# A third block of adaptive weights moved from the matmul engine to VectorE in the first layer's input projection

## The chip, the cores and the metric

The kernel runs on one core of one Trainium2 chip. The time is device microseconds (us) of that core for one execution of the whole program. A profiled execution also has a span, which is the time inside it that the trace covers. The core has five engines with queues of their own: PE (TensorE, matmuls), DVE (VectorE), ACT (ScalarE), POOL (GpSimd) and SP (SyncE, which here only issues DMAs). They wait for each other on semaphores.

## What is computed

Two transformer blocks in a row. The first has two layers over 256 tokens `x` and 256 context tokens `ctx`, width 1024. What matters here is the adaptive modulation: three vectors (`c`, `c_ctx`, and `c_2` of the second block) go through SiLU and are multiplied by the large matrices `w_ada` (1024 x 6144 for each layer), and the product gives shifts, scales and gates.

```python
sc, scc = jax.nn.silu(c), jax.nn.silu(c_ctx)
for i in range(DEPTH):                                   # DEPTH = 2
    mod_x = (sc @ w_ada[i] + b_ada[i])[:, None, :]
    mod_c = scc @ w_ada[i] + b_ada[i]
    sh1, sc1, ga1, sh2, sc2, ga2 = jnp.split(mod_x, 6, axis=-1)
    csh1, csc1, cga1, csh2, csc2, cga2 = jnp.split(mod_c, 6, axis=-1)
    hx = rms_norm(x, g_mix[i]) * (1.0 + sc1) + sh1
    hc = rms_norm(ctx, g_mix[i]) * (1.0 + csc1) + csh1
    zx, zc = hx @ w_in[i], hc @ w_in[i]                  # the input projection
    ...                                                  # attention, pooling and Fourier mixing -> mx, mc
    x = x + ga1 * (mx @ w_out[i])
    fx = rms_norm(x, g_ffn[i]) * (1.0 + sc2) + sh2
    x = x + ga2 * swiglu(fx, w_gate_up[i], w_down[i])
    ...                                                  # ctx likewise, in the first layer only
```

The second block (another attention, an mLSTM, 32 experts) follows. The change doesn't touch it.

## The kernel before

Everything is written out by hand: each engine has a list of instructions in a fixed order, and semaphores tie the lists together. Nothing is moved by a scheduler.

**Weights** come through a ring of ten buffers of 1 MiB in SBUF, `R[0]` to `R[9]`. `Ring.plan` hands out the buffers in turn and skips those that are held. SP issues the loads in the order of planning, and before each load it waits until the buffer's last user is done (`load.used`). One load that waits thus holds back all loads planned after it. In listings the buffers are called R_54 (buffer 0) to R_63 (buffer 9).

**A matrix tile** takes 128 output columns. The weights are split into a high part (ACT, line 1029, into `WH`) and a low part (DVE, line 1039, into `WL`), each of which has two rooms in turn. PE multiplies the high part with both halves of the activations (lines 1071 and 1072, 16 matmuls) and then the low part (line 1079, 8 matmuls). The input projection of a layer has ten tiles. Tiles 0 to 3 are done together (lines 1116 to 1122), tiles 4 to 9 one after another. Tiles 4 and 5 share one load, as do 6 and 7, and 8 and 9. Between the tiles stands the small work that prepares attention: `pe_in_mid` and `pe_in_end` say what PE does inside and behind tile j, `act_in_end` and `dve_in_end` what ACT and DVE do.

**Adaptive weights** are cut into nine blocks b of 1024 x 2048, eight loads of 1 MiB each (b = 0, 1, 2 are the first layer, 3, 4, 5 the second, 6, 7, 8 the second block). There are two ways to multiply one:
- On PE (`pe_ada`, line 670): for each load four matmuls of 32 x 512. These run as fillers; `FILLS` says behind which tile of the first input projection which of them stand, numbered a = 8 to 15 for block 1 and 16 to 23 for block 2.
- On DVE (`dve_weigh`, lines 688 and 692): each of the eight row groups is scaled by its entry of the vector and added up, one instruction of 128 x 2048 for each load and vector. When all eight are done, PE adds up the 128 partitions with four matmuls for each vector against columns of ones, `ER` (`pe_weighed`). This is how blocks 5, 6 and 7 are done, in the feed-forward part of the first layer.

Either way the product is copied by ACT (`act_ada`, line 726), transposed on PE (`pe_ada_turn`, line 742) and added to the bias by DVE (`dve_ada`, line 751). Blocks take these steps in the order of `TURNS`. Block 1 is turned behind tile 6, block 2 in attention.

Of the kernel before, what the change touches and what calls it, by code (L numbers as in the profile page):

```python
# [157 lines left out]
def block_program(nc, A):  # L158
# [535 lines left out]

    def pool_sum_columns(e):

        e.wait_ge(s_mx, MIXED[0])
        e.memset(ER[:, :, :], 0.0).then_inc(s_er, 1)
        e.wait_ge(s_er, 1)
        for v in range(3):  # L700
            e.memset(ER[:, v, v:v + 1], 1.0).then_inc(s_er, 1)

    def pe_weighed(e, b):
        e.wait_ge(s_er, 4)
        e.wait_ge(s_adv, weighed[b, 7][1])
        e.wait_ge(s_at, TURNS.index(b))
        vectors = VECTORS_OF[b]
        for x, v in enumerate(vectors):
            for g in range(4):
                last = e.matmul(PS[6][32 * g:32 * g + 32, :], ER[:, v, :], weighed_sums(b)[x][:, 512 * g:512 * g + 512], start=(x == 0),  # L710
                                stop=(x == len(vectors) - 1))
            last.then_inc(s_amm, 1)
# [726 lines left out]
    def act_in_end(e, i, j):  # L1439
# [2108 lines left out]
```

## Time and profile before

| | us |
|---|---|
| median of three runs | 1547.45 (1545.1 to 1549.38) |
| the profiled execution, its own time | 1549.82 |
| its span | 1546.8 |
| PE busy in the span | 1380.0 (89%) |
| DVE busy | 699.0 (45%) |
| ACT busy | 511.6 (33%) |
| POOL busy | 66.1 (4%) |

Times in the rows count from the start of the span. A timeline row gives start, length, engine, line, operation, output <- inputs and the number of instructions; in brackets is how long the engine stood idle before it and what released it. The input projection of the first layer runs from about 35 us to 120 us, and attention follows.

### The profile page before, as it was taken

How to read it: one execution, taken by the hardware profiler on the slowest of the kernel's cores; microseconds unless marked ns; L12 is line 12 of the kernel's file. 1: busy time of each engine (PE TensorE's matmuls, PEld its weight loads, DVE VectorE, ACT ScalarE, POOL GpSimd, SP SyncE). 2: the span in 40 equal slices, each digit the busy share in tenths (PEclk: the TensorE clock that was granted, in tenths of full speed). 3: DMA queues.
4: the chain of work that ended last, by engine and by line, in shares of the span. 5: the costliest groups of instructions: out<-in, count | busy, mean ns of one | idle time of the engine just before them, and what ended most of it. 6: DMA issues, size and time to landing. Idle time of an engine off the chain costs nothing.

```text
span 1546.8 us, 24550 instructions
## 1 busy us (share of the span) xinstructions
PE 1380.0 (89%) x10275; PEld 1041.1 (67%) x10275; DVE 699.0 (45%) x1272; ACT 511.6 (33%) x946; POOL 66.1 (4%) x74
## 2 busy tenths in 40 slices
PE   6999999999999999999999999999987766767665
PEld 3765668887878787757999989899753333333332
DVE  4336545675545344676656567676421101011011
ACT  4426433222222323555444444565410101100001
POOL 1040010000000010201000000000000000000000
PEclk9999999999999999999999999999998868878787
DMA  8990417545854433706665358347899999999995
GB/s 337 412 299 1 158 61 256 188 134 200 294 183 132 146 130 107 232 20 244 224 224 176 114 197 290 105 137 279 362 425 427 425 426 425 426 426 427 426 426 248
DMA packets 159931, 392.39 MB, mean 254 GB/s; under 512 B 11573, under 2 KB 124745, under 8 KB 126026
## 3 DMA queue, kind: packets, MB, share of 16 engines
q1 hardware_dynamic: 159242, 389.34, 66.3%
q8 instruction: 83, 1.36, 0.3%
q10 hardware_dynamic: 576, 1.44, 0.2%
q14 instruction: 30, 0.25, 0.0%
HBM read 389.71 MB, written 1.05 MB: 253 GB/s over the span
## 4 chain that ended last, share of the span: by engine, by line
PE 65%; DMA 24%; ACT 4%; DVE 4%; issue 2%; SPq 1%; DVEq 0%; ACTq 0%
DMA R<-in_w_dram 22%; PE ps L1071 15%; PE ps L1072 15%; PE ps L1079 15%; PE ps L3121 3%; PE ps L1122 2%; PE ps L670 2%; PE ps L1116 2%; PE ps L1117 2%; DMA R<-in_w_ada_dram 2%; PE ps L1572 1%; PE ps L1549 1%; PE ps L3171 1%; PE ps L1517 1%; PE ps L1636 1%
## 5 line engine op out<-in xcount | busy, mean ns | idle before, releaser
L1039 DVE TENSOR_TENSOR WL<-R,WH 128x1024 fp32r<-128x1024 f32 (+1 forms) x201 | 225.1, 1136 | 163.8 <-ACT WH L1029 163.8
L3121 PE MATMUL ps<-R,XG 128*32 128x256 f32 x2048 | 177.6, 509 | 115.2 <-DMA R<-in_w_dram 109.6
L1071 PE MATMUL ps<-HH,WH 128*128 128x256 f32 (+2 forms) x872 | 272.9, 333 | 0.0
L1072 PE MATMUL ps<-HL,WH 128*128 128x256 f32 (+2 forms) x872 | 269.9, 331 | 0.0
L1029 ACT ACTIVATE WH<-R 128x1024 fp32r<-128x1024 f32 (+1 forms) x201 | 189.9, 961 | 139.3 <-PE ps L1079 105.5
L3121 PEld LDWEIGHTS ps<-R,XG 128*32 128x32 f32 x2048 | 87.9, 140 | 198.1 <-issue 182.2
L1071 PEld LDWEIGHTS ps<-HH,WH 128*128 128x128 f32 (+1 forms) x872 | 164.6, 189 | 25.5 <-issue 8.6
L1072 PEld LDWEIGHTS ps<-HL,WH 128*128 128x128 f32 (+1 forms) x872 | 164.0, 188 | 16.5
L1079 PE MATMUL ps<-HH,WL 128*128 128x256 f32 (+2 forms) x872 | 164.9, 331 | 0.0
L1071 PE MATMUL ps<-GH,WH 128*128 128x512 f32 (+1 forms) x480 | 154.2, 340 | 1.3 <-ACT WH L1029 1.3
L1072 PE MATMUL ps<-GL,WH 128*128 128x512 f32 (+1 forms) x480 | 153.4, 339 | 0.0
L1079 PEld LDWEIGHTS ps<-HH,WL 128*128 128x128 f32 (+1 forms) x872 | 133.8, 187 | 17.8 <-issue 1.1
L3160 DVE TENSOR_TENSOR HT<-ps,SIL 128x128 f32<-128x128 f32 x32 | 9.3, 292 | 299.8 <-ACT SIL L3154 299.8
L3130 ACT ACTIVATE U<-ps 128x256 f32<-128x256 f32 x32 | 19.8, 618 | 334.6 <-PE ps L3121 334.6
L1071 PEld LDWEIGHTS ps<-GH,WH 128*128 128x128 f32 x480 | 90.3, 188 | 14.2 <-issue 3.5
L1072 PEld LDWEIGHTS ps<-GL,WH 128*128 128x128 f32 x480 | 90.2, 188 | 10.8
L1079 PE MATMUL ps<-GH,WL 128*128 128x512 f32 (+1 forms) x480 | 93.4, 340 | 0.0
L1079 PEld LDWEIGHTS ps<-GH,WL 128*128 128x128 f32 x480 | 75.7, 188 | 11.0
L1176 DVE SCALAR_TENSOR_TENSOR XT<-ps,MOD,XT 128x256 f32<-128x256 f32 x80 | 36.3, 480 | 92.4 <-PE ps L1079 92.3
L1854 ACT ACTIVATE GH<-TMP 128x512 fp32r<-128x512 f32 (+1 forms) x44 | 23.1, 525 | 138.7 <-DVE TMP L1864 138.7
L3171 PE MATMUL ps<-R,HT 128*32 128x256 f32 x1024 | 63.6, 390 | 3.1 <-DVE HT L3160 3.1
L692 DVE SCALAR_TENSOR_TENSOR R<-R,SC,R 128x2048 f32<-128x2048 f32 x28 | 65.1, 2346 | 0.0
(509 smaller groups left out, 1723.2 us busy)
## 6 DMA issues: line engine op xcount, KB each, us to landing
R<-in_w_dram SPq DMA_DIRECT2D x192, 1024.0 KB, 26.7
R<-in_w_ada_dram SPq DMA_DIRECT2D x72, 1024.0 KB, 7.9
R<-in_w_gate_up_dram SPq DMA_DIRECT2D x40, 1024.0 KB, 6.5
R<-in_w_in_dram SPq DMA_DIRECT2D x20, 1024.0 KB, 8.0
R<-in_w_down_dram SPq DMA_DIRECT2D x16, 768.0 KB, 4.5
R<-in_w_down_dram SPq DMA_DIRECT2D x16, 640.0 KB, 4.2
R<-in_w_in_dram SPq DMA_DIRECT2D x8, 512.0 KB, 7.5
R<-in_w_out_dram SPq DMA_DIRECT2D x16, 256.0 KB, 8.3
```

Of the source, the lines that this page charges most:

```text
L670: last = e.matmul(PS[6][32 * g:32 * g + 32, :], SC[:, k, :], R[load.slot][:, 512 * g:512 * g + 512], start=(k == 0), stop=(k == 7))
L692: e.scalar_tensor_tensor(sums[x][:, :], R[load.slot][:, :], SC[:, k, v:v + 1], sums[x][:, :], ALU.mult, ALU.add)\
L1029: last = e.activation(H, w, ACT.Copy)
L1039: last = e.tensor_tensor(L, w, H.bitcast(F32), ALU.subtract)
L1071: e.matmul(b[0:n, 0:N], H[:, k, 0:n], xh(k, N), start=(begins and k == ks[0]), stop=False)
L1072: e.matmul(b[0:n, 0:N], H[:, k, 0:n], xl(k, N), start=False, stop=False)
L1079: last = e.matmul(b[0:n, 0:N], L[:, k, 0:n], xh(k, N), start=False, stop=(k == K - 1))
L1116: e.matmul(b[:, 0:N], room[t0 + j][0][:, k, :], xh(k, N), start=(k == 0), stop=False)
L1117: e.matmul(b[:, 0:N], room[t0 + j][0][:, k, :], xl(k, N), start=False, stop=False)
L1176: e.scalar_tensor_tensor(XT[:, j, sl], bank_of(t)[:, sl], MOD[:, i, gate + j, col:col + 1], XT[:, j, sl], ALU.mult, ALU.add).then_inc(s_xr, 1)
L3121: mm = e.matmul(PS[4][32 * g:32 * g + 32, 0:256], x[:, 4 * hf + k, :], w[g // 2][:, k, 256 * (g % 2):256 * (g % 2) + 256], start=(hf == 0 ...
L3171: mm = e.matmul(PS[6][32 * g:32 * g + 32, 0:256], HT[b % 2][:, 2 * hf + k, :], w[:, k, 256 * g:256 * g + 256], start=(hf == 0 and k == 0), ...
```

## The change

Block 2 is no longer multiplied on PE, but weighed on DVE with two vectors (`c` and `c_ctx`) while the input projection runs: loads 0 and 1 before tile 4's low part, then one load behind each of the tiles 0, 1, 4, 5, 6 and 7 of the list (`WEIGHED_AT`). Its eight loads take the places in the queue that block 1's had, and block 1's eight loads those of block 2. Block 1's products now stand behind tile 6 (a = 8, 9, 10) and tile 7 (a = 11 to 15), and it is turned behind tile 8. The first buffer for the weighted sums is taken out of the ring until block 2 is added up, and so is the buffer of its load 0. Block 5 is weighed with one vector instead of two. POOL makes a second set of columns of ones, `ER0`, early.

```diff
-ON_PE = (0, 1, 2, 3, 4, 8)
+ON_PE = (0, 1, 3, 4, 8)
-VECTORS_OF = {5: (0, 1), 6: (2,), 7: (2,)}
+VECTORS_OF = {2: (0, 1), 5: (0,), 6: (2,), 7: (2,)}
...
+    SUMS_BEHIND = {2: 16, 5: 24, 6: 24, 7: 24}
...
         plan_tiles(A["w_in"][i], [512, 640], 512)
         plan_queries(A["w_in"][i], 0, N)
-        plan_ada(6 if i else 4)
+        if i:
+            plan_ada(6)
+        else:
+            plan_weighed(2, (0, 4))
         plan_queries(A["w_in"][i], 1, N)
-        plan_ada(more)
+        if i == 0:
+            plan_weighed(2, (4, 6))
         consts.append(const_load("k_mix", K_END))
-        plan_ada(more)
+        if i == 0:
+            plan_weighed(2, (6, 8))
         plan_tiles(A["w_in"][i], [768, 896], N)
...
+        columns = ER0 if b == 2 else ER
...
             if b == 1:
-                e.wait_ge(s_z, 1)
+                e.wait_ge(s_zf, FIRST_COPY[0] + 1)
...
+        if (i, j, r) == (0, 0, 0):
+            e.wait_ge(s_mod, TURNS.index(1) + 1)
...
-    FILLS = {3: (8, 9, 10, 11), 4: (12, 13), 5: (14, 15), 6: (16, 17), 7: (18, 19), 8: (20, 21), 9: (22, 23)}
+    FILLS = {6: (8, 9, 10), 7: (11, 12, 13, 14, 15)}
...
         elif j == 8:
             for h in range(2):
                 pe_turn_queries(e, i, h)
+            if i == 0:
+                pe_ada_turn(e, 1)
+        elif j == 9 and i == 0:
+            pe_weighed(e, 2)
...
             for h in range(2):
                 dve_turn_queries(e, i, h)
+            if i == 0:
+                dve_ada(e, 1)
...
+        if i == 0 and j in WEIGHED_AT:
+            dve_weigh(e, 2, WEIGHED_AT[j])
+
+    WEIGHED_AT = {0: 2, 1: 3, 4: 4, 5: 5, 6: 6, 7: 7}
...
+        if i == 0:
+            for k in range(2):
+                dve_weigh(e, 2, k)
         dve_linear(e, t0, 10, lambda j: dve_in_end(e, i, j), begun=4)
...
             pool_first_norm(e, lambda k: MOD[:, 0, k, 1:2])
+            pool_sum_columns(e, ER0, 0)
             pool_windows(e, 0)
-            pool_sum_columns(e)
+            pool_sum_columns(e, ER, 4)
```

DVE around tiles 7 to 9, before (line 1039 makes the low part `WL` of a tile: 7, 8 and 9 here; line 1390 and on turn the keys, 1238 and 1371 prepare the Fourier weights and the queries):

```order
L1039 TENSOR_TENSOR WL_67<-R_56,WH_65 128x1024 [waits s_wh]
L1390 TENSOR_TENSOR MU_110<-ps,RES 128x256 [waits d_cs,s_rp]
L1391 TENSOR_TENSOR KTr<-KTr,RES 128x256
L1393 TENSOR_TENSOR KTr<-KTr,MU_110 128x256 [waits s_rope]
L751 TENSOR_TENSOR MOD<-ps,VEC 128x48 [waits s_atr]
L1039 TENSOR_TENSOR WL_66<-R_61,WH_64 128x1024 [waits s_wh]
L1238 COPY FW<-ps 128x512 [waits s_fm]
L1371 SCALAR_TENSOR_TENSOR QT<-QT,VEC,ps 128x512 [waits s_hbc] x2
L1039 TENSOR_TENSOR WL_67<-R_61,WH_65 128x1024 [waits s_wh]
```

The same stretch now (line 698 is the weighing, of load 6 from R_55 and load 7 from R_58):

```order
L1039 TENSOR_TENSOR WL_67<-R_59,WH_65 128x1024 [waits s_wh]
L1392 TENSOR_TENSOR MU_111<-ps,RES 128x256 [waits d_cs,s_rp]
L1393 TENSOR_TENSOR KTr<-KTr,RES 128x256
L1395 TENSOR_TENSOR KTr<-KTr,MU_111 128x256 [waits s_rope]
L698 SCALAR_TENSOR_TENSOR R_57<-R_55,SC,R_57 128x2048 [waits s_adv,d_ring1]
L698 SCALAR_TENSOR_TENSOR R_56<-R_55,SC,R_56 128x2048
L1039 TENSOR_TENSOR WL_66<-R_55,WH_64 128x1024 [waits s_wh]
L1238 COPY FW<-ps 128x512 [waits s_fm]
L1373 SCALAR_TENSOR_TENSOR QT<-QT,VEC,ps 128x512 [waits s_hbc] x2
L698 SCALAR_TENSOR_TENSOR R_57<-R_58,SC,R_57 128x2048 [waits s_adv,d_ring4]
L698 SCALAR_TENSOR_TENSOR R_56<-R_58,SC,R_56 128x2048
L1039 TENSOR_TENSOR WL_67<-R_55,WH_65 128x1024 [waits s_wh]
```

Load 6 is weighed ahead of tile 8's low part, and load 7 between it and tile 9's.

PE between the last matmuls of tile 7 and the first of tile 8, before (line 670 is `pe_ada`):

```order
L1079 MATMUL ps<-HH,WL_67 128x512 x8
L1232 MATMUL ps<-WPF,R_63 128x128 x4
L1364 MATMUL ps<-RSQ,HPK 128x512 x2
L670 MATMUL ps<-R_59,SC 32x512 x4
L670 MATMUL ps<-R_60,SC 32x512 x4
L1071 MATMUL ps<-HH,WH_64 128x512
```

And now (line 676 is `pe_ada`, a = 11 to 15 of block 1):

```order
L1079 MATMUL ps<-HH,WL_67 128x512 x8
L1232 MATMUL ps<-WPF,R_54 128x128 x4
L1366 MATMUL ps<-RSQ,HPK 128x512 x2
L676 MATMUL ps<-R_63,SC 32x512 x4
L676 MATMUL ps<-R_58,SC 32x512 x4
L676 MATMUL ps<-R_59,SC 32x512 x4
L676 MATMUL ps<-R_60,SC 32x512 x4
L676 MATMUL ps<-R_61,SC 32x512 x4
L1071 MATMUL ps<-HH,WH_64 128x512
```

Five loads instead of two are multiplied between the two tiles, four of them in buffers 4 to 7 (R_58 to R_61).

SP from the load of tiles 6 and 7 to the first load of `w_out`, before (`s_amm` counts PE's adaptive products, `s_wl` the low parts made, `s_adv` DVE's weighings):

```order
L337 DMA R_56<-in_w_in_dram 128x8x256 [waits s_amm]
L366 DMA R_57<-in_w_ada_dram 128x2048 [waits s_amm]
L366 DMA R_58<-in_w_ada_dram 128x2048 [waits s_amm]
L366 DMA R_59<-in_w_ada_dram 128x2048 [waits s_amm]
L366 DMA R_60<-in_w_ada_dram 128x2048 [waits s_wl]
L337 DMA R_61<-in_w_in_dram 128x8x256 [waits s_amm]
L366 DMA R_62<-in_w_ada_dram 128x2048 [waits s_amm]
L366 DMA R_54<-in_w_ada_dram 128x2048 [waits s_amm]
L366 DMA R_55<-in_w_ada_dram 128x2048 [waits s_amm]
L366 DMA R_56<-in_w_ada_dram 128x2048 [waits s_wl]
L354 DMA R_57<-in_w_out_dram 64x4x256 [waits s_amm]
```

And now, from load 7 of block 2 (R_58) on:

```order
L396 DMA R_58<-in_w_ada_dram 128x2048 [waits s_adv]
L338 DMA R_59<-in_w_in_dram 128x8x256 [waits s_adv]
L367 DMA R_60<-in_w_ada_dram 128x2048 [waits s_adv]
L367 DMA R_61<-in_w_ada_dram 128x2048 [waits s_wl]
L367 DMA R_62<-in_w_ada_dram 128x2048 [waits s_adv]
L367 DMA R_63<-in_w_ada_dram 128x2048 [waits s_adv]
L338 DMA R_55<-in_w_in_dram 128x8x256 [waits s_adv]
L367 DMA R_58<-in_w_ada_dram 128x2048 [waits s_adv]
L367 DMA R_59<-in_w_ada_dram 128x2048 [waits s_wl]
L367 DMA R_60<-in_w_ada_dram 128x2048 [waits s_amm]
L367 DMA R_61<-in_w_ada_dram 128x2048 [waits s_amm]
L355 DMA R_62<-in_w_out_dram 64x4x256 [waits s_amm]
```

Both loads of the projection and four of block 1's loads now wait for a weighing on DVE. The load of tiles 8 and 9 takes the buffer of load 6 (R_55), and the load of a = 12 that of load 7 (R_58).

## Rows read from the trace of the kernel before

**Rows 1.** Windows: PE, PEld, DVE, ACT, POOL busy us (x), PEclk, DMA share, GB/s

```profile
60.00:80.00 20.00, 20.00 (x112) 11.45 (x116) 4.86 (x10) 10.40 (x15) 0.00 (x0) 1.00 1.03 415
80.00:100.00 20.00, 20.00 (x118) 12.26 (x110) 6.35 (x11) 8.52 (x10) 9.64 (x8) 1.00 0.91 315
100.00:120.00 20.00, 20.00 (x104) 12.86 (x100) 8.10 (x16) 1.79 (x3) 6.48 (x5) 1.00 0.71 211
```

**Rows 2.** Timeline of PE, tiles 6 to 9 and first scores

```profile
90.12 0.66 PE L742 MATMUL ps<-RES,AT 128*128 128x128 f32 x4
...
98.26 1.92 PE L670 MATMUL ps<-R,SC 128*32 128x512 f32 x16
100.11 0.50 PE L1071 MATMUL ps<-HH,WH 128*128 128x512 f32 x1
...
108.88 1.92 PE L670 MATMUL ps<-R,SC 128*32 128x512 f32 x16
...
117.39 1.92 PE L670 MATMUL ps<-R,SC 128*32 128x512 f32 x16
...
120.31 1.13 PE L1517 MATMUL ps<-KTr,QT 64*128 64x512 f32 x4
```

**Rows 3.** Timeline of DVE in the input projection

```profile
46.46 2.35 DVE L1039 TENSOR_TENSOR WIL<-R,WIH 128x1024 fp32r<-128x1024 f32 x2
...
60.01 0.47 DVE L601 COPY VEC<-ps 128x304 f32<-128x304 f32 x1 [3.53 <-PE ps L596]
...
97.31 0.69 DVE L1238 COPY FW<-ps 128x512 f32<-128x512 f32 x1 [3.02 <-PE ps L1232]
98.38 1.41 DVE L1371 SCALAR_TENSOR_TENSOR QT<-QT,VEC,ps 128x512 f32<-128x512 f32 x2 [0.38 <-PE ps L1364]
```

**Rows 4.** Windows, the columns of rows 1: from DVE's copy to 90 us

```profile
60.00:90.00 30.00, 30.00 (x170) 17.12 (x170) 7.40 (x14) 14.43 (x20) 1.67 (x2) 1.00 1.02 414
```

**Rows 5.** Weighing: block 5's first pair of adds in the timeline, then line 1039

```profile
277.37 4.61 DVE L692 SCALAR_TENSOR_TENSOR R<-R,SC,R 128x2048 f32<-128x2048 f32 x2
281.90 2.35 DVE L1039 TENSOR_TENSOR WL<-R,WH 128x1024 fp32r<-128x1024 f32 x2
```

**Rows 6.** Issue to landing: two adaptive loads (358:377 us), then four column loads (280:320)

```profile
L395 SPq DMA_DIRECT2D R<-in_w_ada_dram x2: 340/340/341, 374.5 to 376.1; - x2
DMA to landing us min/median/max: 4.9/5.6/6.3
...
L337 SPq DMA_DIRECT2D R<-in_w_gate_up_dram x4: 379/379/379, 284.3 to 316.7; - x4
DMA to landing us min/median/max: 3.7/4.7/5.7
```

**Rows 7.** Timeline of ACT: tile 8's high part

```profile
91.93 1.04 ACT L1029 ACTIVATE WH<-R 128x1024 fp32r<-128x1024 f32 x1
```

**Rows 8.** Timeline: DVE and POOL side by side, DVE alone at 585.76

```profile
576.64 2.78 DVE L1039 TENSOR_TENSOR WL<-R,WH 128x768 fp32r<-128x768 f32 x2
576.80 1.94 POOL L821 TENSOR_TENSOR TMP<-TMP,TMP 128x512 f32<-128x512 f32 x1 [6.47 <-DVE TMP L808]
...
585.76 1.70 DVE L1039 TENSOR_TENSOR WL<-R,WH 128x768 fp32r<-128x768 f32 x2 [2.06 <-ACT WH L1029]
```

**Rows 9.** Timeline of POOL: the window sums behind tile 6

```profile
88.25 1.08 POOL L1285 TENSOR_TENSOR ZS<-ZP 128x535 f32<-128x535 f32 x1 [28.27 <-ACT ZP L1208]
...
91.91 1.30 POOL L1290 TENSOR_TENSOR ZS<-ZS,R 64x512 f32<-64x512 f32 x1
```

**Rows 10.** Windows, the columns of rows 1: the projection's first matmuls

```profile
34.00:36.00 2.00, 0.44 (x2) 0.39 (x3) 1.46 (x2) 1.97 (x4) 2.00 (x3) 1.00 0.09 25
36.00:38.00 2.00, 2.00 (x8) 1.47 (x6) 2.00 (x4) 1.97 (x4) 2.00 (x2) 0.63 0.48 70
38.00:40.00 2.00, 2.00 (x6) 1.51 (x5) 1.42 (x3) 1.94 (x5) 2.00 (x2) 0.51 0.73 299
```

**Rows 11.** The page's chain that ended last, by engine

```profile
PE 65%; DMA 24%; ACT 4%; DVE 4%; issue 2%; SPq 1%; DVEq 0%; ACTq 0%
```

More of the change, by code:

```diff
@@ L199, in block_program @@
     ER = at("ER", [128, 3, 32], F32, oZ + 18 * KB)
+    ER0 = at("ER0", [128, 3, 32], F32, oG + 43 * KB + 256)
     ZT = [at(f"ZT{i}", [128, 512], F32, oG + 2 * KB * i) for i in range(3)]
@@ L369, in ada_rows @@
         return ada_src[b // 3][128 * k:128 * k + 128, 2048 * (b % 3):2048 * (b % 3) + 2048]
-    N_SUMS = sum(len(v) for v in VECTORS_OF.values())
+    SUMS_BEHIND = {2: 16, 5: 24, 6: 24, 7: 24}
     def multiplied(a):
-        return a + 1 + (N_SUMS if a >= 32 else 0)
+        return a + 1 + sum(len(VECTORS_OF[b]) for b, n in SUMS_BEHIND.items() if a >= n)
     def plan_ada(n):
@@ L385, in summed_up @@
     def summed_up(b):
-        return 32 + sum(len(VECTORS_OF[c]) for c in VECTORS_OF if c <= b)
+        return SUMS_BEHIND[b] + sum(len(VECTORS_OF[c]) for c in VECTORS_OF if c <= b)
     def plan_weighed(b, n):
@@ L693, in dve_weigh, with pool_sum_columns @@
                 .then_inc(s_adv, 1)
[L695 to L699, printed above, removed]
+    def pool_sum_columns(e, columns, made):
+        if made:
+            e.wait_ge(s_mx, MIXED[0])
+        e.memset(columns[:, :, :], 0.0).then_inc(s_er, 1)
+        e.wait_ge(s_er, made + 1)
         for v in range(3):
-            e.memset(ER[:, v, v:v + 1], 1.0).then_inc(s_er, 1)
+            e.memset(columns[:, v, v:v + 1], 1.0).then_inc(s_er, 1)
     def pe_weighed(e, b):
-        e.wait_ge(s_er, 4)
+        columns = ER0 if b == 2 else ER
+        e.wait_ge(s_er, 4 if b == 2 else 8)
         e.wait_ge(s_adv, weighed[b, 7][1])
@@ L709, in pe_weighed @@
             for g in range(4):
-                last = e.matmul(PS[6][32 * g:32 * g + 32, :], ER[:, v, :], weighed_sums(b)[x][:, 512 * g:512 * g + 512], start=(x == 0),
+                last = e.matmul(PS[6][32 * g:32 * g + 32, :], columns[:, v, :], weighed_sums(b)[x][:, 512 * g:512 * g + 512], start=(x == 0),
                                 stop=(x == len(vectors) - 1))
@@ L755, in parameters @@
         return max(TURNS.index(b) for b in range(stop)) + 1
-    TURNED_AT = {17: 1}
     def pe_fill(e, a):
         pe_ada(e, a)
-        if a in TURNED_AT:
-            pe_ada_turn(e, TURNED_AT[a])
     def act_fill(e, a):
@@ L766, in act_fill @@
             act_ada(e, ON_PE[a // 8])
-    def dve_fill(e, a):
-        if a in TURNED_AT:
-            dve_ada(e, TURNED_AT[a])
     STREAMS = (1, 2, 2, 1, 1)
@@ L1228, in pe_four_weights @@
         e.wait_ge(s_z, i + 1)
-        e.wait_ge(s_mod, 7 if i else 2)
+        e.wait_ge(s_mod, 7 if i else 1)
         for j in range(2):
@@ L1305, in pool_windows @@
         e.tensor_tensor(streams_in(x1, n), streams_in(B, n), streams_in(x1, n), ALU.subtract).then_inc(s_pm, 1)
-    FILLS = {3: (8, 9, 10, 11), 4: (12, 13), 5: (14, 15), 6: (16, 17), 7: (18, 19), 8: (20, 21), 9: (22, 23)}
+    FILLS = {6: (8, 9, 10), 7: (11, 12, 13, 14, 15)}
     def fills_of(i, j):
-        return {8: (38,), 9: (39,)}.get(j, ()) if i else FILLS.get(j, ())
+        return {8: (30,), 9: (31,)}.get(j, ()) if i else FILLS.get(j, ())
     def head_job(i, q):
@@ L1452, in act_in_end @@
             act_fill(e, a)
+        if j == 9 and i == 0:
+            act_ada(e, 2)
     def dve_in_end(e, i, j):
@@ L1472, in dve_in_end @@
                 dve_turn_queries(e, i, h)
+            if i == 0:
+                dve_ada(e, 1)
         elif j == 9:
             dve_four_rows(e, i, 0, 0)
-        for a in fills_of(i, j):
-            dve_fill(e, a)
         if j == 9 and i == 0:
             dve_four_rows(e, i, 0, 1)
+        if i == 0 and j in WEIGHED_AT:
+            dve_weigh(e, 2, WEIGHED_AT[j])
+    WEIGHED_AT = {0: 2, 1: 3, 4: 4, 5: 5, 6: 6, 7: 7}
     A_LAYER, A_STREAM, A_KEYS = (0, 0, 1), (0, 1, 0), (4, 2, 4)
@@ L1892, in waiting @@
         return lambda k: e.wait_ge(*ready(k))
-    GAP = {1: tuple(range(24, 32)), 2: tuple(range(32, 38)), 3: tuple(range(40, 44)), 4: tuple(range(44, 48))}
+    GAP = {1: tuple(range(16, 24)), 2: tuple(range(24, 30)), 3: tuple(range(32, 36)), 4: tuple(range(36, 40))}
     def pe_layer(e, i):
```

## The prediction

> **What bounds the kernel now.** I read three views in this order. The windows first: in the three stretches of 20 us from 60 to 120 us PE is busy for all 20 us, while DVE works for 5 to 8 us and the DMA engines are full up to about 90 us [rows 1]. So in the input projection PE sets the pace, and the loads are ahead of it. Then PE's timeline, for what the fillers cost there: 16 matmul records, that is two adaptive products, take 98.26 to 100.11, so one product is 0.93 us [rows 2]. Then DVE's timeline, for what stands in its queue between the low parts [rows 3, 4]. What follows the projection (attention, the feed-forward, the second block) hangs on its end: the chain that ended last is 65% PE and 24% DMA, and those DMA parts are the experts' weights at the end, whose stream begins when PE has used up earlier buffers [rows 11]. I take a shift of the first score matmul, 120.31 us now [rows 2], as a shift of the end.
>
> **What is taken from PE.** Eight products leave: 8 x 0.93 = 7.4 us. Adding up block 2's two sums takes eight matmuls, the count of two products, in the place of the fillers at 117.39 us: 1.9 us [rows 2]. Block 5 loses four matmuls, 0.9 us. If nothing waits, PE gains 7.4 - 1.9 + 0.9 = 6.4 us. The eight weighings that block 5 loses stand where PE sets the pace and are counted as nothing. The memsets of `ER0` come when POOL has nothing else, and cost nothing.
>
> **What DVE gets.** A pair of adds, start to the next instruction, takes 277.37 to 281.90, so 4.53 us for a load with two vectors [rows 5]. Loads 0 and 1 fit: DVE is done with the low part of tile 3 at 48.81, two pairs and tile 4's low part take it to at most 59.1, and at 60.01 it starts on the copy for which it waits on PE's transposes anyway [rows 3]. From there it has no time to spare. Up to 90 us it had 7.40 us of its own work, the low parts of tiles 5, 6 and 7 and everything small among it [rows 4]. Five pairs (loads 2 to 6) stand between these, 22.65 us. Load 6 is thus done at 60.0 + 7.4 + 22.7 = 90.1 us at the earliest.
>
> **The chain that this starts.** Load 6 lies in the buffer that the load of tiles 8 and 9 takes, and load 7 in that of a = 12. SP issues in order. So:
> - At 90.1 the load of tiles 8 and 9 may be issued, with an empty queue. Column loads in a thin queue land 3.7 to 5.7 us after issue; I take the median, 4.7 [rows 6].
> - ACT's high part of tile 8 takes 1.04 [rows 7], DVE's low part 1.18, half of 2.35 [rows 5].
> - Still ahead of load 7 in DVE's queue: 0.69 for the Fourier weights and 1.41 for two query heads [rows 3]. Then the pair for load 7, 4.53.
> - Only now may a = 12 be issued. The nearest adaptive loads landed after 4.9 and 6.3, being two in a row; I take 4.9 [rows 6]. The loads a = 13, 14 and 15 stand behind it in SP's queue and land one by one, at 415 GB/s [rows 1] 2.53 us for each MiB: 7.6.
> - PE multiplies a = 15: 0.93. Only then does it come to tile 8, since all five products behind tile 7 stand ahead of it in its queue.
>
> The sum is 90.1 + 4.7 + 2.2 + 2.1 + 4.5 + 4.9 + 7.6 + 0.9 = 117.0, where tile 8 began at 100.11 [rows 2]: 16.9 us late. PE itself gets to a = 12 much sooner. It stood at 98.26 with ten products behind it, and has three now and no turn of block 1: 6.5 + 0.7 us earlier, less a wait of 1 to 2 us for the keys, whose scaling on DVE is now behind load 4. So PE stands idle from about 93.5 us until a = 12 lands, and again between the loads. What was to be hidden on DVE thus comes back through the ring of buffers.
>
> **DVE and POOL side by side.** POOL's window sums start when ACT has copied tile 6, at 88.25 now [rows 9], and eight fillers fewer make that about 82 us. Then they meet loads 5 and 6 on DVE. What two such neighbours do is seen in the feed-forward part [rows 8]: two DVE instructions with both inputs in SBUF took 2.78 us with a POOL addition starting 0.16 us behind them, and 1.70 alone; the POOL instruction took 1.94. POOL waits for the first, gets in between the two, and the second DVE instruction waits for POOL. If the adds of the weighing do the same, each of POOL's first five operations (1.08 to 1.30 each [rows 9], 6.0 together) holds DVE up once. I take 5.5, since not all of them need meet an instruction of DVE. POOL's second seven come with tile 7, whose copy on ACT now stands behind the late high part of tile 8, and so meet load 7: two more stops of 1.1, 2.2 in all. No row shows a weighing beside POOL, so the bounds are 0 and 5 + 2 operations of 1.3, 9.1. I take 7.7, as the nearest rows are of the same kind of access (two tensors in SBUF).
>
> A page of the Trainium skill speaks to this, "SBUF — State Buffer", in "Who interferes with whom": a VectorE instruction with two inputs in SBUF and a GpSimd instruction that reads SBUF exclude each other for a whole instruction, and whichever starts first blocks the other. By that the weighings wait and the sum is the one with 7.7; without it the sum is the one with 0. The trace agrees for plain additions (2.78 against 1.70 us), and no run so far shows it for weighings.
>
> **Behind the stall.** From tile 8's start to the scores it was 20.20 us [rows 2]. Two fillers (108.88) leave, 1.86; block 1's turn comes in, 0.7 (90.12); the sums take the place of the last fillers. After a stretch with PE nearly idle (0.44 us of work in 2) the granted clock was 0.63 and 0.51 over the next 4 us, the lower level, 1.2 GHz, for most of it, which cost some 1.7 us [rows 10]; the same happens here, between 0 and 3.5. So 20.2 - 1.9 + 0.7 + 1.7 = 20.7: 0.5 more.
>
> **Sum.** 16.9 + 7.7 + 0.5 - 0.9 (block 5) = 24.2 us. The profiled execution took 1549.82, which gives 1574.0; it lies 2.4 above the median of the runs, so against the median, 1547.45, it is 1571.6.
>
> **Rivals.**
> - The weighings don't wait for POOL. Then everything else stands and the sum is 16.5: 1564. For it: no row shows such an instruction beside POOL. Against it: the additions beside POOL [rows 8].
> - Faster than before: the loads come in time, and PE gains its 6.4 us: 1541. It decides itself at a = 15: it must have landed when PE gets there, at some 93.5 us, so load 7 would have to be weighed by 93.5 - 4.9 - 7.6 = 81 us. DVE is then at load 5 [rows 4, 5]. It would need weighings of half the length, and block 5's speak against that [rows 5].
> - The stall is shorter: load 6 is weighed earlier than I count, or the loads land sooner, and some 8 us are lost: 1555.
> - The clock stays low through tiles 8 and 9 once PE has idled for 20 us: the two tiles have some 11 us of matmuls, which would take twice as long: about 9 more than counted, 1581. Before, it was back after 4 us [rows 10].
>
> **How the numbers follow.** Forecast 0.62, no waiting for POOL 0.25, faster 0.05, a shorter stall 0.04, low clock 0.04. The time of the likeliest is 1571.6. The range goes down to the case without POOL with the shortest column load and no clock loss, 16.5 - 1.0 - 1.7 = 13.8, so 1561. It goes up by the longer loads (1.0 + 1.4), a larger POOL term (1.4) and the longer clock loss (1.8) to 24.2 + 5.6 = 29.8, so 1577. Of this kernel a measurement can tell about 0.3%, 4.6 us, from no change. Faster by more has the 0.05; within it 0.02 of the shorter stall; the rest is slower, 0.93.
>
> **What would show it.** In the changed kernel PE should have a gap of about 15 to 25 us ahead of tile 8, ended by loads of `w_ada`; the load of tiles 8 and 9 should be issued at 90 to 97 us and that of a = 12 at 104 to 112; DVE should hardly idle from 60 us to the end of load 6; adds next to POOL's window sums should measure over 2.35 us, or POOL's operations be longer. The rest of the trace should be the old one, moved. If PE has no such gap, or what ends it isn't a load behind a weighing, the chain is wrong. If the adds beside POOL have their old length and spacing, the POOL term is.

## The result, and the profile of the changed kernel

The changed kernel takes 1567.56 us (median of four runs, 1566.44 to 1570.94), the kernel before beside it 1547.54. The ratio is 1.0131, with a 95% interval from 1.0117 to 1.0145: 20.0 us slower, forecast were 24.2. The profiled execution took 1570.94 us with a span of 1569.0, which is 21.1 and 22.2 us more than the profiled execution of before.

The windows come first; the columns are those of [rows 1].

```profile
60.00:80.00 20.00, 19.26 (x82) 13.79 (x80) 18.86 (x17) 11.37 (x16) 0.28 (x6) 1.00 0.77 279
80.00:100.00 20.00, 14.46 (x86) 8.31 (x84) 14.09 (x8) 4.99 (x6) 12.01 (x5) 0.90 0.42 143
100.00:120.00 20.00, 4.86 (x24) 0.60 (x24) 8.53 (x6) 1.04 (x2) 12.68 (x7) 0.50 0.50 195
...
96.00:126.00 30.00, 10.08 (x38) 2.75 (x39) 9.24 (x7) 3.08 (x4) 12.68 (x7) 0.50 0.64 218
```

PE, which was busy for all 60 us of these three windows [rows 1], now works for 38.6. DVE has changed from 4.86 to 18.86 us in the first window. The DMA engines, at 0.91 in the second window of [rows 1], are at 0.42 there now: there are free DMA engines and a waiting PE at the same time, so something holds the loads back. The view of waits, for PE from 60 to 140 us (engine and line, what it waited for: us in all, times, longest), has only two lines:

```profile
PE ps L676 <- DMA R<-in_w_ada_dram: 21.5, 4, 19.6
PE ps L1380 <- DVE KTr L1373: 0.7, 1, 0.7
```

The timeline of PE shows where. Line 676 is an adaptive product, line 1071 a tile's first matmul, line 1529 the first scores (1517 in [rows 2]):

```profile
93.39 1.07 PE L676 MATMUL ps<-R,SC 128*32 128x512 f32 x8
114.07 1.94 PE L676 MATMUL ps<-R,SC 128*32 128x512 f32 x8 [19.61 <-DMA R<-in_w_ada_dram]
116.57 1.93 PE L676 MATMUL ps<-R,SC 128*32 128x512 f32 x8 [0.56 <-DMA R<-in_w_ada_dram]
119.01 1.94 PE L676 MATMUL ps<-R,SC 128*32 128x512 f32 x8 [0.51 <-DMA R<-in_w_ada_dram]
121.72 1.93 PE L676 MATMUL ps<-R,SC 128*32 128x512 f32 x8 [0.77 <-DMA R<-in_w_ada_dram]
123.58 0.80 PE L1071 MATMUL ps<-HH,WH 128*128 128x512 f32 x1
...
143.69 1.13 PE L1529 MATMUL ps<-KTr,QT 64*128 64x512 f32 x4
```

The product a = 11 ends at 94.5, and a = 12 has to wait 19.61 us for its load. Tile 8 begins at 123.58 (100.11 in [rows 2]) and the scores at 143.69 (120.31). What held the load back stands on SP (338 is the load of tiles 8 and 9, 367 the four loads from a = 12):

```profile
94.15 0.38 SPq L338 DMA_DIRECT2D R<-in_w_in_dram  x1
109.15 1.99 SPq L367 DMA_DIRECT2D R<-in_w_ada_dram  x4
```

and on DVE, whose line 698 is a weighing pair:

```profile
61.07 0.47 DVE L607 COPY VEC<-ps 128x304 f32<-128x304 f32 x1 [3.55 <-PE ps L602]
...
79.35 4.61 DVE L698 SCALAR_TENSOR_TENSOR R<-R,SC,R 128x2048 f32<-128x2048 f32 x2
83.88 1.22 DVE L1039 TENSOR_TENSOR WL<-R,WH 128x1024 fp32r<-128x1024 f32 x1
85.02 0.41 DVE L1392 TENSOR_TENSOR MU<-ps,RES 128x256 f32<-128x256 f32 x1
85.35 0.96 DVE L1393 TENSOR_TENSOR KTr<-KTr,RES 128x256 f32<-128x256 f32 x1
86.35 1.18 DVE L1395 TENSOR_TENSOR KTr<-KTr,MU 128x256 f32<-128x256 f32 x1
87.45 6.67 DVE L698 SCALAR_TENSOR_TENSOR R<-R,SC,R 128x2048 f32<-128x2048 f32 x2
100.59 1.23 DVE L1039 TENSOR_TENSOR WL<-R,WH 128x1024 fp32r<-128x1024 f32 x1 [6.47 <-ACT WH L1029]
101.73 0.68 DVE L1238 COPY FW<-ps 128x512 f32<-128x512 f32 x1
102.33 1.39 DVE L1373 SCALAR_TENSOR_TENSOR QT<-QT,VEC,ps 128x512 f32<-128x512 f32 x2
103.65 5.48 DVE L698 SCALAR_TENSOR_TENSOR R<-R,SC,R 128x2048 f32<-128x2048 f32 x2
```

The pair for load 6 ends at 94.12 and SP issues the tile load 0.03 us later. The pair for load 7 ends at 109.13 and SP issues a = 12 at 109.15. Each release is a weighing, and each is followed by a full trip from issue to landing: PE gets a = 12 at 114.07, and ACT starts the high part of tile 8 at 99.50.

```profile
99.50 1.06 ACT L1029 ACTIVATE WH<-R 128x1024 fp32r<-128x1024 f32 x1 [12.80 <-DMA R<-in_w_in_dram]
```

**The whole difference lies ahead of the scores.** In the profile of every kernel run here, what follows the first score matmul takes the same within 4 us, so the scores' start can be read as the time, to within those 4 us. Starts and spans in us:

| kernel | copy on DVE (line 601 before) | first scores | span | span less scores |
|---|---|---|---|---|
| before | 60.01 | 120.31 | 1546.8 | 1426.5 |
| after | 61.07 | 143.69 | 1569.0 | 1425.3 |
| e1 | 60.84 | 125.37 | 1549.6 | 1424.2 |
| e2 | 59.92 | 124.73 | 1549.1 | 1424.4 |
| e3 | 59.82 | 135.84 | 1559.0 | 1423.2 |
| e4 | 59.92 | 128.55 | 1551.8 | 1423.3 |
| e6 | 60.03 | 120.31 | 1545.7 | 1425.4 |
| e7 | 59.91 | 125.46 | 1549.8 | 1424.3 |
| v1 | 60.70 | 125.74 | 1551.2 | 1425.5 |
| v2 | 60.69 | 129.33 | 1552.7 | 1423.4 |
| v3 | 59.98 | 118.19 | 1540.9 | 1422.7 |
| v3 again | 60.61 | 118.83 | 1545.1 | 1426.3 |
| v4 | 60.77 | 117.63 | 1543.2 | 1425.6 |

The copy's start varies by 1.2 us between executions, and by 0.6 between the two of v3, which are one kernel. So its shift can't be put down to the change.

### The profile page after: what moved, and what is told of

It is laid out like the page before. It is cut to its first block, busy times and chain, and to the rows that moved or that the text cites. A ratio compares the mean times of both kernels' runs of the same rounds, so it can differ in the third digit from the quotient of the medians.

```text
span 1569.0 us, 24457 instructions
## 1 busy us (share of the span) xinstructions
PE 1372.5 (87%) x10219; PEld 1039.5 (66%) x10219; DVE 719.7 (46%) x1280; ACT 511.7 (33%) x946; POOL 74.4 (5%) x78
## 4 chain that ended last, share of the span: by engine, by line
PE 62%; DMA 24%; DVE 7%; ACT 4%; issue 2%; SPq 1%; DVEq 0%; ACTq 0%
DMA R<-in_w_dram 22%; PE ps L1071 14%; PE ps L1072 14%; PE ps L1079 14%; PE ps L3136 3%; DMA R<-in_w_ada_dram 2%; DVE R L698 2%; PE ps L1122 2%; PE ps L1116 2%; PE ps L1117 2%; PE ps L1584 1%; PE ps L1561 1%; PE ps L676 1%; PE ps L3186 1%; PE ps L1529 1%
## 5 line engine op out<-in xcount | busy, mean ns | idle before, releaser
L3136 PE MATMUL ps<-R,XG 128*32 128x256 f32 x2048 | 170.5, 492 | 123.5 <-DMA R<-in_w_dram 116.6
L698 DVE SCALAR_TENSOR_TENSOR R<-R,SC,R 128x2048 f32<-128x2048 f32 x35 | 84.4, 2428 | 0.1
```

The lines of the kernel that those rows point to most:

```text
L698: e.scalar_tensor_tensor(sums[x][:, :], R[load.slot][:, :], SC[:, k, v:v + 1], sums[x][:, :], ALU.mult, ALU.add)\
L3136: mm = e.matmul(PS[4][32 * g:32 * g + 32, 0:256], x[:, 4 * hf + k, :], w[g // 2][:, k, 256 * (g % 2):256 * (g % 2) + 256], start=(hf == 0 ...
```

## The experiments

The theory: PE stands because the loads that it needs next take buffers that DVE frees late, in SP's order. Rivals: it is GpSimd beside the weighings that costs most; or the work on DVE costs its length wherever it stands; or it is PE's order alone. Kernels e are meant to change one thing each (e2 turns out to change two), kernels v look for a version that keeps the moved work and loses the stall. The measured times have their own runs of before beside them, with medians of 1548.1 to 1548.6.

**e1: the four late products without their loads.** The products a = 12 to 15 read the buffers of a = 8 to 11 once more, and the four loads are left out.

```diff
-        plan_ada(2 * more)
+        for a in range(12, 16) if i == 0 else ():
+            ada.append(ada[a - 4])
+            ada[a - 4].used = (s_amm, multiplied(a))
```

> Of the changed kernel only this differs: the products a = 12 to 15 read the buffers of a = 8 to 11, and their own four loads are left out, so block 1's values are wrong; DVE weighs all of block 2 as before. My theory (PE stands because a = 12 to 15 are loaded only behind the weighing of load 7): PE goes on after a = 11 and then waits only for tile 8's weights, whose load still hangs on load 6; tile 8 begins at about 101 us instead of 123.6, and the time falls by some 22 to 24 us to 1543 to 1546. Rival 1 (DVE is simply too full, and low parts made late would hold PE up whatever the loads): PE waits for low parts instead, and the time stays above 1560. Rival 2 (the low clock after the idle stretch carries most of it): the time falls only by the clock's part, some 5 us.

Measured: 1551.36 us, ratio 1.0013 [1.0002, 1.0024]. Some 16 us of the 20 go with four waits for loads, so these waits are the cause of most of it, and both rivals are out. (The four loads are gone here as well as the waits; e4 below keeps the loads.) But the kernel is not as fast as theory said. Its PE timeline shows why (here line 1388 turns the query heads, 1386 in after):

```profile
100.06 0.47 PE L1073 MATMUL ps<-HH,WH 128*128 128x512 f32 x1 [2.42 <-ACT WH L1031]
...
111.43 3.78 PE L1388 MATMUL ps<-QT,R 128*128 128x256 f32 x8 [4.27 <-DVE QT L1375]
```

Tile 8 begins at 100.06, as before. Then PE waits 4.27 us for query heads 3 and 4, which stand in DVE's queue behind the pair of load 7, and what follows that wait runs at half speed (3.78 us, 1.89 in after; the granted clock is 0.51 from 112 to 116 us). These two are 4.27 + 1.89 = 6.2 us, and 1551.4 - 6.2 = 1545.2, an estimate, is in the range of theory. So behind the ring there was a second wait of the same origin, hidden in after because PE came so late.

**e2: one vector instead of two.** Block 2 is weighed with one vector alone, so that half of its weighing is left out.

```diff
-VECTORS_OF = {2: (0, 1), 5: (0,), 6: (2,), 7: (2,)}
+VECTORS_OF = {2: (0,), 5: (0,), 6: (2,), 7: (2,)}
```

> Of the changed kernel only this differs: block 2 is weighed with the vector c alone, and the context's part of it is left out. A load costs DVE one instruction of 2.3 us instead of two. My theory: the whole chain moves forward with the weighings; load 6 is weighed at about 82 us instead of 94, load 7 at about 97 (it then waits for PE's tile 7), a = 15 lands at about 109, tile 8 begins at about 110 instead of 123.6: 1553 to 1557. If the length of the weighings is not what sets the chain, the time stays at 1565 to 1568.

Measured: 1552.56, ratio 1.0028 [1.0016, 1.0041]; theory had 1553 to 1557. This brings 15 us back, but not all:

```profile
100.61 1.93 PE L676 MATMUL ps<-R,SC 128*32 128x512 f32 x8 [7.42 <-DMA R<-in_w_ada_dram]
...
124.73 1.13 PE L1529 MATMUL ps<-KTr,QT 64*128 64x512 f32 x4
```

The edit does two things. With one vector there is one buffer of sums less to hold, so the ring has a buffer more and the loads fall into other buffers. The load of tiles 8 and 9 now takes that of load 5 (issued at 76.84), a = 12 that of load 6 (81.67), and load 7's goes to a = 13. PE thus takes a = 11 and a = 12 without a wait, and the 7.42 us are the wait for a = 13. SP issues three loads, not four, at the end of load 7's weighing (95.64):

```profile
95.66 1.28 SPq L367 DMA_DIRECT2D R<-in_w_ada_dram  x3
```

The longest wait is 7.42 instead of 19.61 us: a release that comes earlier shortens the wait, as the chain has it. But the 15 us are not the price of half the weighing alone. One load fewer behind load 7 is some 2.5 us of them, an estimate from the spacing of the late products in after, and the expectation, which had all four behind load 7, said 110 us for tile 8's start where it was 106.90.

**e3: GpSimd out of the way.** The window sums wait until the last weighing is done; the rest is the kernel after.

```diff
         e.wait_ge(s_pads, PADS[i])
+        if i == 0:
+            e.wait_ge(s_adv, weighed[2, 7][1])
```

> Of the changed kernel only this differs: POOL's window sums wait until the last load is weighed, so that no weighing stands beside a POOL operation. My theory: the pair of load 6 takes 4.6 us instead of 6.7, that of load 7 4.6 instead of 5.5, the two key additions 0.4 each instead of 1.0 and 1.2; together 4 us off the chain, so 1562 to 1565. The rival by which POOL costs as much as I predicted (7.7 us) gives 1560; the one by which it costs nothing, 1567.5.

Measured: 1561.76, ratio 1.0087 [1.0062, 1.0111], where after has 1.0131: 6 to 7 us less. That is just under theory's range, and the interval, some 4 us to either side, takes in the rival of 1560 too. So the time rules out only that GpSimd costs nothing, and the size is read from the trace. In DVE's timeline both pairs have the length of [rows 5]:

```profile
84.89 4.61 DVE L698 SCALAR_TENSOR_TENSOR R<-R,SC,R 128x2048 f32<-128x2048 f32 x2
...
98.73 4.61 DVE L698 SCALAR_TENSOR_TENSOR R<-R,SC,R 128x2048 f32<-128x2048 f32 x2
```

Copy to end of load 6 is 29.7 us (59.82 to 89.50), against 33.05 in after: GpSimd costs DVE 3.3 us there, and 0.9 at load 7, 4.2 in all. From the copy to the scores e3 takes 76.0 us and after 82.6, so 6.6 less. Of the 2.4 us beyond DVE's part 2.3 are PE's clock, which is back sooner in e3 (last section); that GpSimd has a part in this isn't shown. GpSimd's cost is real, a fifth of the loss on DVE and a third at most with the clock, and not the main cause.

**e4: the late products behind tile 9.** The products a = 12 to 15, block 1's turn and block 2's sums go behind tile 9. The ring and its loads stay.

```diff
-    FILLS = {6: (8, 9, 10), 7: (11, 12, 13, 14, 15)}
+    FILLS = {6: (8, 9, 10), 7: (11,), 9: (12, 13, 14, 15)}
...
```

> The ring and its loads are those of the changed kernel, but PE takes the products a = 12 to 15 behind tile 9, not ahead of tile 8, and block 1 is turned after them. My theory (a load that is late costs what stands behind it in PE's order): tiles 8 and 9 run from about 101 us while a = 12 to 15 are on their way; a = 15 lands at 121.7 as before, and the scores begin at about 126 instead of 143.7: 17 us less, 1549 to 1552. Rival 1 (DVE too full): low parts hold tiles 8 and 9 up, above 1558. If the order on PE makes no difference, 1567.5.

Measured: 1553.89, ratio 1.0035 [1.002, 1.0051]; expected was 1549 to 1552, so a little worse. No product waits for its load any more. Two shorter waits remain, one on each of DVE's late results:

```profile
99.14 0.76 PE L1071 MATMUL ps<-HH,WH 128*128 128x512 f32 x1 [5.84 <-ACT WH L1029]
...
110.54 3.02 PE L1384 MATMUL ps<-QT,R 128*128 128x256 f32 x8 [1.86 <-DVE QT L1371]
```

The first is the tile load behind load 6, issued at 93.00; the second the heads behind load 7. The place of the late products in PE's order is thus worth 14 us. Some 6 are left for what DVE delays directly, with the low clock behind the first wait in them (0.50 from 98 to 102 us).

**e7: e4 with GpSimd held until load 6's pair is done.** Beside the order of the loads, the dealing of the products that goes with it differs from v3, too.

```diff
         e.wait_ge(s_pads, PADS[i])
+        if i == 0:
+            e.wait_ge(s_adv, weighed[2, 6][1])
```

> e4 (products a = 12 to 15 and block 1's turn behind tile 9, old order of the loads) with GpSimd's window sums held until load 6's pair is done. It differs from v3 in the order of the loads alone. Theory (the load of tiles 8 and 9 is set off by load 6's pair): the pair takes 4.61, ends at 89.5 instead of 93.0, the tile load is issued there, tile 8 begins at 95 to 96 instead of 99.14 with PE waiting some 2 to 3 us, and the time is 1547 to 1550, that is 2 to 4 us over v3 (1545.5). Rival (the order of the loads is worth nothing once GpSimd is out of the way): as v3, 1544.5 to 1546.5.

Measured: 1550.89, ratio 1.001 [1.0, 1.0021]. The pair ends at 89.6, the tile load is issued at 89.62, and PE waits for half as long:

```profile
96.26 0.47 PE L1071 MATMUL ps<-HH,WH 128*128 128x512 f32 x1 [2.94 <-ACT WH L1029]
...
107.63 3.44 PE L1386 MATMUL ps<-QT,R 128*128 128x256 f32 x8 [2.73 <-DVE QT L1373]
```

Tile 8 is there 0.3 us after the time that theory gave. The time is just over the end of its range. The wait for the heads grew by as much, from 1.86 to 2.73: PE came to them 3.8 us earlier than in e4, and DVE had them only 2.9 earlier (106.84 against 109.75).

**v1: the tile load ahead.** e4 with the load of tiles 6 and 7 planned ahead of load 6, and that of tiles 8 and 9 between loads 6 and 7. The expectation has the latter ahead of both loads; it is ahead of load 7 alone. What counts is its buffer, which is now that of load 2, weighed by 65.9 us. The products are dealt anew, a = 10, 11 behind tile 7 and a = 12 behind tile 8.

```diff
             plan_weighed(2, (4, 6))
+            plan_tiles(A["w_in"][i], [768, 896], N)
         consts.append(const_load("k_mix", K_END))
         if i == 0:
-            plan_weighed(2, (6, 8))
-        plan_tiles(A["w_in"][i], [768, 896], N)
-        plan_ada(2 * more)
+            plan_weighed(2, (6, 7))
+        else:
+            plan_tiles(A["w_in"][i], [768, 896], N)
         plan_tiles(A["w_in"][i], [1024, 1152], N)
-        plan_ada(2 * more)
+        if i == 0:
+            plan_weighed(2, (7, 8))
+        plan_ada(4 * more)
...
```

> Kernel after with the load of tiles 8 and 9 planned ahead of loads 6 and 7 of the weighed block, and with the products a = 12 to 15, block 1's turn and block 2's sums behind tiles 8 and 9. Theory (the queue held the two tile loads behind the weighing): PE no longer waits for tile 8's weights (5.84 us at 99.14 in e4, 0), tile 8 begins before 96 and its products run at granted clock 1.00 (in e4 0.63 a pair-step for six of its steps, against 0.40); what stays is the wait for query heads 3 and 4 behind load 7's pair on VectorE (1.9 us in e4, perhaps 4 here, as PE comes earlier). e4 had 1553.9; less 4 to 7: 1547 to 1550. Rival (VectorE's stream from 61 to 110 us sets the end whatever the queue does): VectorE's turned queries still end at 117 as in e4 and the time stays at 1552 to 1555.

Measured: 1552.69, ratio 1.0025 [1.0014, 1.0036]. Theory failed on the time. The load of tiles 8 and 9 is issued at 65.93, tile 8 begins without a wait at 94.01, at full clock, as said, and then:

```profile
94.01 0.49 PE L1074 MATMUL ps<-HH,WH 128*128 128x512 f32 x1
...
106.22 3.78 PE L1387 MATMUL ps<-QT,R 128*128 128x256 f32 x8 [5.10 <-DVE QT L1374]
```

The wait for the heads is 5.10, since PE now comes 5 us earlier to the same queue on DVE. The rival, that DVE's stream sets the end, gave the right time. Its marker was wrong: DVE's heads did come 4 us earlier than in e4 (105.42 against 109.75), which was not enough.

**v2: load 7's pair behind the heads, too.** v1 with that pair at the end of tile 8's step, and GpSimd held as in e7.

```diff
-    WEIGHED_AT = {0: 2, 1: 3, 4: 4, 5: 5, 6: 6, 7: 7}
+    WEIGHED_AT = {0: 2, 1: 3, 4: 4, 5: 5, 6: 6, 8: 7}
```

> v1 with load 7's pair moved on VectorE behind the query heads and their rotation (end of tile 8's step), and GpSimd's window sums held until load 6's pair is done. Theory (VectorE was late by its own stream: pair 4.61 and 0.9 to 2.1 of contention ahead of the heads): no wait for heads 3 and 4 on PE, the clock stays at 1.00 through tiles 8 and 9, scores begin at 118 to 122 as before (120.31), and the time is 1543 to 1548, that is no difference to before or a gain of up to 0.3%. Rival (the moved products only change places: before they filled PE's waits in tiles 3 to 9): PE idles in tiles 3 to 7 instead and the time is 1550 or more.

Measured: 1556.31, ratio 1.0055 [1.003, 1.0079]: a miss for theory, on the far side. The time is the rival's, but not for its reason: PE is busy for all of 80 to 110 us. The heads come in time, with no wait on PE at line 1389, but the pair now ends at 114.7. SP holds the loads from a = 14 for it (issued at 114.77), and the stall of after is back on a smaller scale:

```profile
119.62 1.93 PE L679 MATMUL ps<-R,SC 128*32 128x512 f32 x8 [8.12 <-DMA R<-in_w_ada_dram]
```

**v3: GpSimd held alone.** v1 with the window sums behind load 6's pair, load 7's pair where it was: the diff of e7, on v1.

> v1 with GpSimd's window sums alone held until load 6's pair is done (load 7's pair stays ahead of query heads 3 and 4). By theory load 6's pair takes 4.61 instead of 6.67 and ends some 4 us earlier, as in e3 (89.5 against 94.1), so the heads come earlier by up to 4 us less what load 7's pair now loses beside GpSimd (0.9 to 2.1): 1545 to 1549, between v1 and v2. Rival (GpSimd's sums are needed early): PE waits for the mixed keys instead, 1552 or more.

> v3 beside v4 on one chip, to tell a difference of 1 us and to see whether v3 stands below the kernel before: by the first measurement 1545.5 against 1548.1, ratio 0.9983. Theory: 0.997 to 0.9995. Rival (that measurement was the chip's): 1.000 or more.

Measured: 1545.47, ratio 0.9983 [0.9973, 0.9994], and in a second measurement 1546.03, ratio 0.9971 [0.996, 0.9983]. The moved work and the ring can live together, and the kernel is some 3 us, 0.2 to 0.3%, faster than before. PE's timeline and two of its windows:

```profile
101.48 1.99 PE L1389 MATMUL ps<-QT,R 128*128 128x256 f32 x8 [1.06 <-DVE QT L1376]
...
118.19 1.13 PE L1529 MATMUL ps<-KTr,QT 64*128 64x512 f32 x4
```

```profile
80.00:100.00 20.00, 20.00 (x108) 12.08 (x107) 19.79 (x15) 6.98 (x8) 9.80 (x5) 1.00 0.47 174
100.00:120.00 20.00, 18.06 (x104) 9.86 (x104) 13.48 (x20) 2.39 (x4) 10.83 (x8) 1.00 0.97 286
```

PE is busy for 20.00 us of the first window although DVE has no time to spare (19.79). The wait for the heads is 1.06, and the clock stays at 1.00. Counted from the copy on DVE, the scores are 2.1 us earlier than before (58.2 against 60.3).

**v4: GpSimd held for load 7 as well.**

```diff
-            e.wait_ge(s_adv, weighed[2, 6][1])
+            e.wait_ge(s_adv, weighed[2, 7][1])
```

> v3 with GpSimd's window sums held until load 7's pair is done, not load 6's. Theory (what is left of the wait for query heads 3 and 4, 1.06 us in v3, is the pair's 5.65 instead of 4.61 and the low part's 2.31 instead of 1.22 beside GpSimd): both fall to 4.61 and 1.22, the wait goes, and the time is 1 us under v3: 1543.5 to 1546. Rival (GpSimd's sums end at some 112 to 118 us instead of 111 and are by then waited for, or hold DVE up in the rotation of the query heads): 1546 to 1549.

Measured: 1546.69, ratio 0.998 [0.997, 0.9991], no different from v3 beside it. That is just over theory's range and in the rival's. In the trace theory holds on what it named: DVE's pair and the low part are back to their length, as its timeline shows, and the heads are there in time,

```profile
93.67 4.61 DVE L701 SCALAR_TENSOR_TENSOR R<-R,SC,R 128x2048 f32<-128x2048 f32 x2
98.19 1.22 DVE L1042 TENSOR_TENSOR WL<-R,WH 128x1024 fp32r<-128x1024 f32 x1
```

```profile
101.03 1.89 PE L1389 MATMUL ps<-QT,R 128*128 128x256 f32 x8
```

and the scores begin 56.9 us after the copy, 1.3 less than in v3. A difference of 1 us is within what these runs leave open, so the time decides neither for theory nor for the rival.

**e6: does weighing cost where PE doesn't wait for DVE?** In the kernel before, PE is busy for all 60 us from 260 to 320, where DVE weighs block 5. e6 is that kernel with block 5 weighed with one vector, its eight other weighings (18 us of DVE) and four small matmuls left out.

```diff
-VECTORS_OF = {5: (0, 1), 6: (2,), 7: (2,)}
+VECTORS_OF = {5: (0,), 6: (2,), 7: (2,)}
```

> Kernel before with block 5 (weighed in the gate and up projections' stretch) weighed with one vector instead of two: leaves out the other vector's weighing, 8 instructions of 2.3 us, 18.4 us of VectorE, and 4 small products. Theory (weighing costs time where VectorE has work behind it and nothing where it has idle time, as there: row pair of 4.61 inside idle stretches): 1546 to 1548, no difference. Rival (each weighing costs a set price wherever it stands, as e2 suggests with 1567.6 - 1552.6 = 15 us for 8 instructions): 1532 to 1537.

Measured: 1547.61, ratio 0.9999 [0.9988, 1.001]. Eight weighings and a buffer of sums less brought 15 us in e2 and nothing here. So a weighing has no set price in this kernel; it has the price of what waits behind it.

**What they say together.** Holding GpSimd is worth 3.0 us with the old order of the loads (e4 to e7) and 7 with the new one (v1 to v3). The new order is worth 5 us with GpSimd held (e7 to v3) and 1.2 with GpSimd running (e4 to v1), and these 1.2 can't be told from nothing, as each ratio is good to some 2 us. Neither measure shows its worth alone, because PE waits for two things, the tile load behind load 6 and the heads behind load 7: what is won at the first wait is waited for at the second. v3, the first kernel without a long wait at either of these or at a late product, was the first to beat the kernel before.

## Why the prediction was right

It named the direction, the place, the gap on PE (19.6 us ahead of a = 12, said were 15 to 25), both issues (tile load 94.15, said 90 to 97; a = 12 at 109.15, said 104 to 112) and the time within 4.0 us. The mechanism is the one that it told: late weighings free buffers late, and what is loaded into these stands ahead of tile 8. Its steps, each from after's timelines above:

| step | said, us | measured, us | from |
|---|---|---|---|
| DVE's copy to the end of load 6, without GpSimd | 30.1 | 29.7 | e3, 59.82 to 89.50 |
| GpSimd's first five operations | 5.5 | 3.3 | 61.07 to 94.12 is 33.05, less 29.7 |
| column load, issue to ACT's start | 4.7 | 5.35 | 94.15 to 99.50 |
| high and low part of tile 8 | 2.2 | 2.2 | 99.50 to 101.73 |
| Fourier weights, two heads | 2.1 | 1.9 | 101.73 to 103.65 |
| load 7's pair with GpSimd | 4.5 + 2.2 | 5.5 | 103.65 to 109.13 |
| a = 12, issue to PE | 4.9 | 4.9 | 109.15 to 114.07 |
| three further loads | 7.6 | 7.65 | 114.07 to 121.72 |
| last product | 0.9 | 1.9 | 121.72 to 123.58 |
| tile 8 to the scores | 20.7 | 20.1 | 123.58 to 143.69 |

**The mis-sized term is GpSimd's: 7.7 us said, 4.2 measured.** The mechanism was as told. In after's timeline of POOL (GpSimd) the operation at 88.75, 1.3 us long in [rows 9], lasts 3.22, since it waits for the first add of load 6's pair and then holds up the second:

```profile
82.93 3.11 POOL L1287 TENSOR_TENSOR ZS<-ZP 128x535 f32<-128x535 f32 x1 [21.88 <-ACT ZP L1208]
86.11 1.14 POOL L1289 TENSOR_TENSOR ZS<-ZS 64x533 f32<-64x533 f32 x1
...
88.75 3.22 POOL L1292 TENSOR_TENSOR ZS<-ZS,R 64x512 f32<-64x512 f32 x1
92.05 3.20 POOL L1294 TENSOR_TENSOR ZP<-ZS,ZP 128x512 f32<-128x512 f32 x1
```

What failed was the count, that each of the operations delays DVE by its length. Five operations were counted as 5.5 us and gave 3.3. Four of them delayed DVE: by 0.5 and 0.8 us on the two key additions (0.96 and 1.18 us, 0.42 each in e3) and by 1.0 on each add of load 6's pair (3.38 and 3.37 us, half of 4.61 in e3). The first waited 2.0 us itself, for DVE's add and for the low part behind it (to 85.02), and the fifth ran into DVE's idle time behind load 6. At load 7, two stops of 1.1 were counted and 0.9 us was lost. The prediction had no row for weighings, and now there are two: 6.67 us for the pair beside GpSimd and 4.61 without (e3). The Trainium skill's page "SBUF — State Buffer", section "SBUF: two separate sides", says that a VectorE instruction with two SBUF inputs and a GpSimd instruction that reads SBUF exclude each other for a whole instruction. The trace agrees.

**What made up for part of it** are a column load that landed 0.65 us later than the median taken, the copy's start 1.06 us later by itself, and the last product, costed at its length of full clock though the prediction itself had the clock low behind the gap. Tile 8 was said to be 24.6 us late (16.9 + 7.7) and was 23.5. To come so near is in part luck: the copy's start is noise, and the two others happened to be off the other way than GpSimd's term.

**From the trace to the time.** The scores come 23.4 us later, where 25.1 were said (16.9 + 7.7 + 0.5). What follows them is 1.2 us shorter, so the span grows by 22.2; the time of the profiled execution grows by 21.1 and the median by 20.0. Part of these steps is noise: the copy's start is 1.06 us of the 23.4, and the profiled run of after was the slowest of its four. No row tells more of it.

**The rest.** Block 5's four matmuls, 0.9 us, can't be told from nothing: e6 leaves out four such matmuls and eight weighings at 0.9999 [0.9988, 1.001]. The rival "faster" needed load 7 weighed by 81 us; it was weighed at 109. But v3 shows that its gain was there in principle: with the stall gone PE idles for 2.7 us from 60 to 120 (57.33 us of work in the three windows), and 5.5 saved (7.4 - 1.9) less 2.7 idle is near the 2.1 us by which the scores came earlier. The rival "no waiting for GpSimd" stands at 1564, which is nearer to the measured 1567.56 than the 1571.6 of the forecast; the pair's 6.67 us against 4.61 in e3 rules it out, not the time. The rival "a shorter stall" has nothing for it: load 6 was weighed at 94.12, not earlier than counted. Of the rival "low clock" the last section shows what was right.

## What to carry to other kernels

Moving work from the bounding engine to one with idle time is free only if nothing that the bounding engine needs stands behind it: look at the new engine's queue and at every buffer that the moved work holds, for what is loaded into it next. A ring that is issued in order turns one late release into a wait for everything behind it; so plan the urgent load into a buffer that something prompt frees, keep a sharer of the port out of the stretch, and place the work that waits for late loads where PE isn't held by it. Expect two such measures to show little alone when there are two waits in a row.

## What the runs showed of the hardware

**The clock after the gap.** The prediction took 0 to 3.5 us for it from [rows 10]. In after the granted clock was 0.50, the 1.2 GHz level, all through from 96 to 126 us (window above), and it rose behind that (same columns):

```profile
124.00:126.00 2.00, 2.00 (x6) 1.52 (x6) 0.71 (x1) 1.26 (x2) 0.00 (x0) 0.50 1.14 283
126.00:128.00 2.00, 2.00 (x9) 1.59 (x8) 0.52 (x1) 0.00 (x0) 0.00 (x0) 0.83 1.12 240
128.00:130.00 2.00, 2.00 (x10) 0.78 (x8) 0.00 (x0) 0.00 (x0) 0.00 (x0) 1.00 1.11 291
```

All four late products ran at the low level, 1.93 us each, and yet cost little, since each next load came after 2.5 us; only the last product and tile 8's first matmuls (0.63 against 0.40) lay on the path. In e3, with the same four products 2.5 to 2.9 us apart (2.4 to 2.7 in after), the clock was back already for the last (1.07 us, tile 8 to scores 18.7 instead of 20.1 us):

```profile
116.15 1.07 PE L676 MATMUL ps<-R,SC 128*32 128x512 f32 x8 [1.05 <-DMA R<-in_w_ada_dram]
117.15 0.50 PE L1071 MATMUL ps<-HH,WH 128*128 128x512 f32 x1
```

No run tells why it came back earlier there; that stays open.

**Who gets the port.** GpSimd's operation at 82.93 came while a weighing ran and had to wait for it and for DVE's next instruction, 2.0 us in all; that at 88.75 came while a weighing ran and got in behind it, ahead of the next. The same first operation took 3.12 us in v1, so this was no accident. The Trainium skill's page "SBUF — State Buffer", section "SBUF: two separate sides", says that whichever of the two starts first has the port for the whole instruction. It leaves open who is next when both are kept waiting, and these runs show it both ways without settling it.
